# Fetching every expert row of both tables with one request, and summing all rows on TensorE

### Which function is being tuned?

```python
def peer_ffn(h, wq, subkeys, u_tab, v_tab):
...
    def block(args):
        tb, ib, gb = args
        act = jax.nn.gelu(jnp.einsum('phkd,pd->phk', u_tab[ib], tb)) * gb
        return jnp.einsum('phk,phkd->pd', act, v_tab[ib])
```

### What was edited?

All 512 rows are fetched as the last 256 were, with one request for both tables. There are 8 buffers of 8 KB until row 208 and 11 from there, since the other three hold something else until then. A buffer is asked for again when TensorE has summed the row in it. The sum follows four ticks behind the dot for all rows, activations are made for two rows at a time, and TensorE sums every row; VectorE's own sum is gone (`ADD_ROWS` is 0). No dot is done ahead of its tick any more, and the ticks at which two rows were taken are gone.

```diff
-ADD_ROWS, ADD_LAG, ADD_FLUSH, ADD_FROM = 80, 13, 95, ROWS
+ADD_ROWS, ADD_LAG, ADD_FLUSH, ADD_FROM = 0, 13, -1, ROWS
...
-V_FROM, V_SLOTS = 208, 14
-
-
-F_FROM, F_SLOTS = 2 * EXPERTS, 11
+V_SLOTS = 14
+
+
 F_ACT, F_DIAG, F_ADD, F_SUM, F_END = 2, 3, 3, 4, 3
-HALF_FROM = 222
-
-
-def old_ticks(k):
-
-    if k < HALF_FROM:
-        return (k,)
-    return tuple(x for x in (2 * k - HALF_FROM, 2 * k - HALF_FROM + 1) if x < F_FROM + TILE_LAG + 5)
-
-
-def rows_at(k, old_lag, lag):
-
-    return [x - old_lag for x in old_ticks(k) if x - old_lag < F_FROM] + [k - lag] * (k - lag >= F_FROM)
-
-
-def group_no(u):
-
-    return u // AGROUP if u < F_FROM else F_FROM // AGROUP + (u - F_FROM) // 2
-
-
-def groups_at(k, old_lag, lag):
-
-    return [(g, AGROUP if g < F_FROM else 2) for g in rows_at(k, old_lag, lag) if 0 <= g < ROWS and g % (AGROUP if g < F_FROM else 2) == 0]
+F_SLOTS, F_WIDE, F_MORE = 8, 208, 11
+
+
+def row_at(k, lag):
+
+    return [k - lag] * (0 <= k - lag < ROWS)
+
+
+def both_slot(u):
+
+    return u % F_SLOTS if u < F_WIDE else (u - F_WIDE) % F_MORE
+
+
+def both_before(u):
+
+    if u < F_WIDE + F_SLOTS:
+        return u - F_SLOTS
+    return u - F_MORE if u >= F_WIDE + F_MORE else None
 
 
 def both_landed(u):
 
-    i, n = (u - F_FROM) % F_SLOTS, 16 * ((u - F_FROM) // F_SLOTS + 1)
-    if i < ERING:
-        return f"u_landed{i}", 16 * F_FROM // ERING + n
-    return f"v_landed{i - 4}", 16 * sum(v_slot(x) // 2 == i - 4 for x in range(F_FROM)) + n
-
-
-def v_slot(v):
-
-    return v % ERING if v < V_FROM else (ERING + v - V_FROM) % V_SLOTS
-
-
-def v_before(v):
-
-    if v < V_FROM:
-        return v - ERING
-    return v - V_SLOTS if v >= V_FROM + V_SLOTS - ERING else None
-
-
-def v_landings(v):
-
-    return 32 * (1 + sum(1 for x in range(v % 2, v, 2) if v_slot(x) == v_slot(v)))
+    i = both_slot(u)
+    return f"u_landed{i}" if i < ERING else f"v_landed{i - ERING}", 16 * sum(both_slot(x) == i for x in range(u + 1))
...
-EARLY = {("qkv", 10): 4, ("gn", 4): 3, ("vtok", 0): 5, ("sa", 0): 2, ("sa", 2): 1, ("on", 0): 6, ("w2", 0): 3, ("w2", 1): 1, ("w2", 2): 1,
-         ("w2", 4): 1, ("w2", 6): 1, ("xscore", 0): 6}
-
-
-def first_table_rows():
-
-    at_tick, at_step, tick_of, u = [], {}, {}, 0
-    for k in range(ROWS + TILE_LAG + 5):
-        at_tick.append(range(u, min(u + 1, 2 * EXPERTS if k < 2 * EXPERTS else ROWS)))
-        u = max(u, at_tick[-1].stop)
-        tick_of.update((x, k) for x in at_tick[-1])
-        for s in SIDE.get(k, ()):
-            at_step[s] = range(u, u + EARLY.get(s, 0))
-            u = at_step[s].stop
-            tick_of.update((x, k) for x in at_step[s])
-    return at_tick, at_step, tick_of
-
-
-U_ROWS, U_EARLY, U_TICK = first_table_rows()
...
-        if U_TICK[32 * u] == k + lead:
+        if 32 * u == k + lead:
...
-        v_row = [at(10240 + s * D, D) for s in range(ERING)] + [at(2048 + s * D, D) for s in range(2)] + [ring[:, 3, s * D:(s + 1) * D] for s in range(4)]
...
-        u_row = [ring[:, (0, 1)[s // 4], s % 4 * D:(s % 4 + 1) * D] for s in range(ERING)]
         both_rows = [ring[:, s // 2, 2 * D * (s % 2):2 * D * (s % 2 + 1)] for s in range(4)]
         both_rows += [at(10240 + 2 * D * s, 2 * D) for s in range(4)] + [at(2048, 2 * D)] + [ring[:, 3, 2 * D * s:2 * D * (s + 1)] for s in range(2)]
 
         def u_part(u):
 
-            return u_row[u % ERING] if u < F_FROM else both_rows[(u - F_FROM) % F_SLOTS][:, 0:D]
+            return both_rows[both_slot(u)][:, 0:D]
 
         def v_part(v):
 
-            return v_row[v_slot(v)] if v < F_FROM else both_rows[(v - F_FROM) % F_SLOTS][:, D:2 * D]
+            return both_rows[both_slot(v)][:, D:2 * D]
...
-            def first_table_row(u):
-                if u % 32 == 0:
-                    pool.wait_ge(S("peer_idx"), u // 32 + 1)
-                if u >= ERING:
-                    pool.wait_ge(S("u_used"), u - ERING + 1)
-                else:
-                    filled(pool, ticket0[f"pq0_{4 * (u // 4) + 3}"])
-                pool.indirect_dma_start(u_row[u % ERING], None, I["peer_u_2"][0],
-                                        bass.IndirectOffsetOnAxis(idxs[:, u // EXPERTS, u % EXPERTS:u % EXPERTS + 1], 0))\
-                    .then_inc(S(f"u_landed{u % ERING}"), 16)
-
             def both_tables_row(u):
 
-                i = u - F_FROM
-                if i == 0:
+                before = both_before(u)
+                if u == 0:
                     pool.wait_ge(S("rows_kept"), F_KEPT)
                 if u % 32 == 0:
                     pool.wait_ge(S("peer_idx"), u // 32 + 1)
-                if i < 4:
-                    pool.wait_ge(S("u_used"), F_FROM - ERING + 2 * i + 2)
-                elif i < F_SLOTS:
-                    pool.wait_ge(S("v_used"), rows_summed(F_FROM - V_SLOTS + 2 * (i - 4) + 2))
-                elif added(u - F_SLOTS):
-                    pool.wait_ge(S("v_added"), rows_added(u - F_SLOTS + 1))
+                if before is None:
+                    filled(pool, ticket0["psc7"])
+                    emptied(pool, ticket0["xout1_7"])
+                elif before >= 0 and added(before):
+                    pool.wait_ge(S("v_added"), rows_added(before + 1))
+                elif before >= 0:
+                    pool.wait_ge(S("v_used"), rows_summed(before + 1))
+                elif u < 4:
+                    filled(pool, ticket0[f"pq0_{4 * (u // 2) + 3}"])
                 else:
-                    pool.wait_ge(S("v_used"), rows_summed(u - F_SLOTS + 1))
-                pool.indirect_dma_start(both_rows[i % F_SLOTS], None, expert_rows,
+                    pool.wait_ge(S("kv_moved"), 32)
+                pool.indirect_dma_start(both_rows[both_slot(u)], None, expert_rows,
                                         bass.IndirectOffsetOnAxis(idxs[:, u // EXPERTS, u % EXPERTS:u % EXPERTS + 1], 0))\
                     .then_inc(S(both_landed(u)[0]), 16)
 
-            for k in TICKS:
-                for u in U_ROWS[k]:
-                    if u < F_FROM:
-                        first_table_row(u)
-                    else:
-                        both_tables_row(u)
-                for v in rows_at(k, V_LAG, ROWS + F_FROM):
-                    if v < 0:
-                        continue
-                    before = v_before(v)
-                    if before is None:
-                        filled(pool, ticket0["psc7"])
-                        emptied(pool, ticket0["xout1_7"])
-                    elif added(before):
-                        pool.wait_ge(S("v_added"), rows_added(before + 1))
-                    elif before >= 0:
-                        pool.wait_ge(S("v_used"), rows_summed(before + 1))
-                    elif v == 0:
-                        pool.wait_ge(S("kv_moved"), 32)
-                    pool.indirect_dma_start(v_row[v_slot(v)], None, I["peer_v_2"][0],
-                                            bass.IndirectOffsetOnAxis(idxs[:, v // EXPERTS, v % EXPERTS:v % EXPERTS + 1], 0))\
-                        .then_inc(S(f"v_landed{v_slot(v) // 2}"), 16)
-                for s in SIDE.get(k, ()):
-                    for u in U_EARLY[s]:
-                        first_table_row(u)
+            for u in range(ROWS):
+                both_tables_row(u)
...
-                for g, w in groups_at(k, AGROUP, 2):
-                    act.wait_ge(S("u_used"), g + w)
-                    act.activation(gelus[:, g % 16:g % 16 + w], dots[:, g % 64:g % 64 + w], ACT.Gelu_apprx_tanh).then_inc(S("gelus_ready"), 1)
-                for d in [x for x in rows_at(k, DIAG_LAG, ROWS) if x < F_FROM] + [k - F_DIAG, k - F_DIAG + 1] * (k - F_DIAG >= F_FROM and k % 2):
+                for g in row_at(k, 2):
+                    if g % 2 == 0:
+                        act.wait_ge(S("u_used"), g + 2)
+                        act.activation(gelus[:, g % 16:g % 16 + 2], dots[:, g % 64:g % 64 + 2], ACT.Gelu_apprx_tanh).then_inc(S("gelus_ready"), 1)
+                for d in (k - F_DIAG, k - F_DIAG + 1) if k % 2 else ():
                     if not 0 <= d < ROWS or added(d):
                         continue
-                    act.wait_ge(S("acts_ready"), group_no(d) + 1)
+                    act.wait_ge(S("acts_ready"), d // 2 + 1)
                     if d >= V_SLOTS and not added(d - V_SLOTS):
                         act.wait_ge(S("v_used"), rows_summed(d - V_SLOTS + 1))
                     act.activation(diag[:, d % V_SLOTS, :], eye2, ACT.Copy, scale=acts[:, d % (AGROUP * ACT_GROUPS):d % (AGROUP * ACT_GROUPS) + 1]).then_inc(S("diag_ready"), 1)
...
-                if u < F_FROM:
-                    dve.wait_ge(S(f"u_landed{u % ERING}"), 16 * (u // ERING + 1))
-                else:
-                    dve.wait_ge(S(both_landed(u)[0]), both_landed(u)[1])
+                dve.wait_ge(S(both_landed(u)[0]), both_landed(u)[1])
...
-                for u in U_ROWS[k]:
+                for u in row_at(k, 0):
                     row_product(u)
```

(41 more changed lines are left out.)

### What did one profiled run look like?

The page is one execution under the profiler, slowest core; times in us unless marked ns, Lnnn a source line. Parts: engine busy times, 40 slices in busy tenths (PEclk is TensorE's granted clock), DMA queues, the critical chain, the costliest instruction groups (busy, mean ns, idle before and its releaser), DMA issues.

```text
span 3891.2 us, 47383 instructions
## 1 busy us (share of the span) xinstructions
PE 3402.1 (87%) x17847; PEld 2214.1 (57%) x17847; DVE 1984.3 (51%) x4549; ACT 939.9 (24%) x2133; POOL 1109.7 (29%) x1281
## 2 busy tenths in 40 slices
PE   7999999999999999899989999998677897655555
PEld 4566545555555578788878887765455544111111
DVE  3341263733222388211363257787778436676764
ACT  4452043200000222110342221125423222212212
POOL 1000003352233100000000136654647663333432
PEclk9999999999999999999999999999788999777877
DMA  4439985997884333699322369998869999999998
GB/s 181 152 131 325 327 266 145 311 312 226 255 244 152 139 127 123 221 384 326 114 87 85 125 260 408 412 393 309 304 238 381 412 380 395 421 421 392 421 421 341
DMA packets 337277, 1076.49 MB, mean 277 GB/s; under 512 B 22728, under 2 KB 101013, under 8 KB 292149
## 3 DMA queue, kind: packets, MB, share of 16 engines
q1 hardware_dynamic: 222688, 508.04, 38.2%
q0 software_dynamic: 113968, 565.16, 36.9%
q10 hardware_dynamic: 420, 0.62, 0.1%
HBM read 1045.43 MB, written 236.98 MB: 330 GB/s over the span
## 4 chain that ended last, share of the span: by engine, by line
PE 66%; DVE 14%; DMA 10%; ACT 5%; issue 4%; POOL 1%; another core or an unknown queue 1%; SPq 0%; DVEq 0%; ACTq 0%; POOLq 0%
PE bank L1005 23%; PE bank L3270 9%; PE bank L3496 5%; DMA arena<-expert_rows,arena 4%; DMA ring<-expert_rows,arena 4%; PE bank L3237 4%; DVE ring L2769 3%; PE bank L3003 3%; PE bank L3069 2%; PE bank L3200 1%; DVE arena L2769 1%; PE bank L745 1%; DVE arena L2663 1%; PE bank L2995 1%; PE bank L2973 1%
## 5 line engine op out<-in xcount | busy, mean ns | idle before, releaser
L3496 PE MATMUL bank<-arena 64*64 64x512 f32 x2520 | 398.9, 702 | 147.0 <-ACT arena L2044 120.6
L1005 PE MATMUL bank<-hT,ring 128*128 128x256 f32 (+1 forms) x1536 | 443.7, 451 | 2.1 <-ACT hT L888 1.7
L1005 PE MATMUL bank<-arena,ring 128*128 128x256 f32 (+1 forms) x1536 | 442.1, 450 | 0.0
L1005 PEld LDWEIGHTS bank<-hT,ring 128*128 128x128 f32 x1536 | 291.1, 190 | 153.4 <-issue 120.2
L1005 PEld LDWEIGHTS bank<-arena,ring 128*128 128x128 f32 x1536 | 291.8, 190 | 148.9 <-issue 121.5
L3270 PE MATMUL bank<-hT,ring 128*128 128x256 f32 x1536 | 361.3, 393 | 16.5 <-DVE hT L2485 10.2
L3496 PE MATMUL bank<-ring,arena 64*64 64x512 f32 x1256 | 240.7, 783 | 134.5 <-ACT arena L2044 131.3
L3270 PEld LDWEIGHTS bank<-hT,ring 128*128 128x128 f32 x1536 | 297.1, 197 | 83.0 <-issue 35.2
L1521 POOL DMA_INDIRECT ring<-in_peer_u,arena x256 | 281.8, 1101 | 214.6 <-DVE ring L2769 98.5
L2769 DVE SCALAR_TENSOR_TENSOR ring<-ring,xT 128x1024 f32<-128x1024 f32 x256 | 309.4, 1221 | 31.6 <-DMA ring<-in_peer_u,arena 29.9
L1563 POOL DMA_INDIRECT arena<-in_peer_v,arena x240 | 270.9, 1129 | 176.5 <-issue 57.8
(11 more groups left out here) (609 smaller groups left out, 5346.4 us busy)
## 6 DMA issues: line engine op xcount, KB each, us to landing
expert_rows<-in_peer_u SPq DMA_DIRECT2D x32, 2048.0 KB, 19.9
expert_rows<-in_peer_v SPq DMA_DIRECT2D x32, 2048.0 KB, 21.8
ring<-in_mlp_w SPq DMA_DIRECT2D x32, 2048.0 KB, 11.4
ring<-in_ada_w SPq DMA_DIRECT2D x24, 2048.0 KB, 10.5
late_weights<-in_mlp_w SPq DMA_DIRECT2D x32, 1024.0 KB, 14.6
ring<-late_weights SPq DMA_DIRECT2D x32, 1024.0 KB
ring<-weights_kept SPq DMA_DIRECT2D x32, 1024.0 KB
s_store<-arena POOLq DMA_DIRECT2D x8, 2816.0 KB, 9.8
```

Source lines behind the costliest of these rows:

```text
L1005: last = pe.matmul(bank[:, 0:hi - lo], w[:, k, m * P:(m + 1) * P], x[:, k, lo:hi], start=(k == 0), stop=(k == 7))
L3496: last = pe.matmul(banks[2 * r + n][QUADS[r if y == 0 else 1 - r], :], diag[QUADS[r], (v + y) % V_SLOTS, :], v_part(v + y)[QUADS[r], 512 * ...
```

### How long did it take before?

| | us |
|---|---|
| time, median of 3 runs (3860.63 to 3866.1) | 3864.22 |
| the profiled execution, its own time | 3893.29 |
| span of the profiled execution | 3891.2 |
| TensorE busy (matmul) | 3402.1 |
| VectorE busy | 1984.3 |
| ScalarE busy | 939.9 |
| GpSimd busy | 1109.7 |

### Faster or slower?

New time over old: 1.0257, so slower.

| | median, us | lowest to highest | runs |
|---|---|---|---|
| before | 3862.43 | 3859.78 to 3866.1 | 4 |
| after | 3961.85 | 3960.45 to 3962.99 | 4 |

The ratio of after to before is 1.0257, with a 95% interval of 1.0239 to 1.0274: the change makes the kernel 99 us slower.

The account below looks back on a forecast made before the run. TensorE and the DMA engines both bound it up to 2520 us, then a chain of waits through projections, dots and row sums to 3141 us; 32 - 25 - 10 + 15 = +12 us gave 3876 us, range 3805 to 3950 us.

Parts of the forecast that it names:

- TensorE's 40 added sums: First 256 rows: TensorE sums 40 more rows, 37.6 us where it is full; 32 us counted as added.
- VectorE's dots no longer done ahead: Chain of waits, 2520 to 3140 us: dots are 12.6%, 78 us; 25 us of that counted as gained.
- One request for both tables: First 256 rows: rows move at 404 GB/s or more, against 398, and a pause goes; 10 us counted as gained.
- The tight loop: First 256 rows: eight slots held until the sum, requests only four rows ahead of their dot; 15 us counted as added.

### Why was the prediction wrong?

The change made the kernel slower, the side that the prediction gave its largest chance, but by 99 us (3862.43 to 3961.85 us) where it forecast 12, and outside its range of 3805 to 3950 us. The main cause is not one: the runs show three costs of the same order, TensorE's added sums (24 to 30 us), rows no longer fetched ahead of their tick (18 us), and engines that must hand each row on within a tick or none (34 us up to the 216th tick, in kernels that fetch half the bytes), and the trace shows a fourth, at the turn from the second to the third tile of tokens (23 us). A tick is a step of the count that all engines walk through, with one row due in each; between the rows, up to about tick 250, stand the side steps, the rest of the second block's work for half of the tokens. In time, the changed kernel loses 38 us by tick 80, 21 more by tick 216, 20 more by tick 256 and 23 more by tick 272, and wins 4 back.

**TensorE's 40 added sums: 32 us forecast.** The step was right. With these sums alone moved to TensorE in the old kernel, that kernel went from 3866.62 to 3893.27 us, 27 us; with VectorE's own sum put back into the changed kernel, it went from 3961.85 to 3938.01 us, 24 us (30 us by the ratios to the old kernel timed beside each). The cost arises where TensorE is full: in the first 80 ticks it is busy 322.19 of 326 us after, 284.16 of 288 us before. With VectorE's sum put back these ticks took 33 us less, of which 24 us were left at the end.

**VectorE's dots no longer done ahead: a gain of 25 us forecast.** This step failed in sign. Such dots did stand in the way of the side steps: with 28 of the 34 of them taken out of the old kernel, ticks 80 to 216 took 14 us less. But a dot done ahead also sets its buffer free and lets the next row be requested, and so it moves bytes while the side steps leave the DMA engines room. Without them ticks 216 to 256 took 123.7 us in place of 89.1, with the DMA engines full, and that kernel was 18 us slower in all (3884.13 against 3866.62 us). The prediction read a third of the dots' share of the chain of waits (12.6%, 78 us) as time to be had, and left out what those dots fetched. At tick 216 the changed kernel is ten rows of both tables behind the old one in its requests, by an estimate 10.5 MB or 25 us at the 421 GB/s of the 40 ticks that follow, and these took 20 us longer.

**One request for both tables: a gain of 10 us forecast.** This step is not borne out: no run took the single request by itself, and none shows a gain of time. What went are TensorE's waits for the second table's rows, 25.7 us of its matmuls between ticks 80 and 216, but waits for ScalarE came in their place. Up to tick 216 the transfers do not set the pace after the change. With the first 256 rows cut to the first table's 4 KB those 216 ticks took 900.1 us, against 899.1 us, with the DMA engines' share down from 0.94 to 0.68 in the first 80 ticks. Behind tick 216 the transfers are full and carry what was not fetched before: there the halved bytes gave 24 us back.

**The tight loop: 15 us forecast, for rows that land late.** The prediction saw a stall coming and named the wrong one. VectorE waited for rows to land 16.6 us in 899 us, and with half the bytes the kernel was no faster up to there. What was tight is the way of a row through the engines: VectorE makes the dot, ScalarE its gelu, VectorE multiplies by the gate, ScalarE scales a small identity matrix with the product, and TensorE sums the row through that matrix. Before the change the gate was applied five ticks behind the gelu, and the scaled identity made three ticks ahead of the sum; after it, in the same tick and one tick ahead. Each engine does its ticks in order, with side steps between the rows, so a side step that is late on ScalarE now holds up TensorE at once: the waits of TensorE's matmuls for ScalarE ahead of row sums between ticks 80 and 216 grew from 11.4 to 49.4 us. In kernels that fetched only the first table's 4 KB of every row, so that 14 buffers suffice for a sum ten ticks behind the dot, ten ticks alone gave 5 us up to tick 216, against a sum four ticks behind; ten ticks with four of them between gelu and gate and three between identity and sum gave 34 us, and cut those waits to 3.4 us (48.4 us with ten ticks alone); the two hops were not tried apart. This was tried only without the second table's bytes, since with eight buffers of both rows there is no room for such a lag; what the distances cost with both tables' bytes stays an inference.

**Not foreseen at all: the end of a tile.** Between ticks 256 and 272 the changed kernel lost 23 us (58.3 against 35.4 us). With two requests and a lag of 13 the second tile was finished after its dots had ended and before the third tile's began, with eleven requests for the third tile already out. Now the finish falls between the rows. VectorE in the changed kernel, by the timeline (start, us, engine, line, instruction, idle before it and what ended that):

```profile
3302.71 0.16 DVE L2736 TENSOR_TENSOR rstd<-rstd,arena 128x2 f32<-128x2 f32 x1 [2.38 <-ACT rstd L1961]
3302.79 2.12 DVE L2670 TENSOR_TENSOR arena<-bank,arena 64x512 f32<-64x512 f32 x3
...
3321.16 0.16 DVE L2736 TENSOR_TENSOR rstd<-rstd,arena 128x2 f32<-128x2 f32 x1 [11.02 <-ACT rstd L1961]
```

And TensorE there, in the same view:

```profile
3305.86 4.01 PE L3401 MATMUL bank<-ident,xT 128*64 128x128 f32 x32 [6.98 <-DVE arena L2670]
3309.79 3.66 PE L3413 MATMUL bank<-arena 64*64 64x512 f32 x32
3313.39 3.72 PE L3189 MATMUL bank<-hT,ring 128*128 128x256 f32 x16
```

TensorE can start the third tile's sums (L3401) only when VectorE has read the second tile's (L2670), and VectorE then waits 11.02 us for the gelu of ScalarE, which stands behind a projection of TensorE (L3189). From 3287 to 3310 us TensorE sums no row, so no buffer comes free, and GpSimd waits 22.2 us with a request. Late rows have a part too: the chain of waits stands until 3294 us, the first 12 us of the stretch, at a row that was requested before it:

```profile
3275.23 18.87 DMA arena<-expert_rows,arena
```

But the bytes are not what makes the stretch long: in the three kernels that fetched 4 KB of every row it took 55.7, 52.0 and 51.6 us, with the DMA engines at a share of 0.53 to 0.55. No run took the finish of the tile alone; that it is the cause is read from the trace.

**A rival that proved small: ScalarE's table loads.** Gelu for two rows instead of four brought 59 table loads in ticks 80 to 136 against 42, each 1.28 us, which looks like 22 of the 31 us lost there. The Trainium skill, "ScalarE: Activation LUTs", section "Table sets: the hidden batching unit", says to group calls by table set; in these runs grouping is worth little. With gelu for two rows as the only change to the old kernel there were 55 loads, those ticks took 7 us more in the profiled execution, and the time went from 3864.23 to 3866.27 us, a ratio of 1.0007 (0.9997 to 1.0017). With half the bytes and those longer hops, gelu for four rows in place of two took 6 us off those ticks, with 43 loads in place of 57. The changed kernel itself was not run with gelu for four rows.

The costs of 24 to 30, 18, 34 and 23 us make 99 to 105 us, against the 99 us measured, but they were measured in different kernels and overlap at the stretch behind tick 216, so the sum is a check on their size and not a proof that nothing else is there.

### What carries over to other kernels?

Work that lies on the chain of waits and also sets a buffer free has two prices: what it delays now, and the transfers that it starts; count the bytes requested by a fixed landmark in both kernels before calling its removal a gain. When two loads are joined into one, the one used late holds its buffer from the time that the one used early is needed, and the distance between stages that in-order engines live on is paid in larger buffers. Test a distance between neighbouring stages, not only the lag from first to last: a longer lag of which one hop stays at a single tick gained 5 us here, and room at the hops 34 us.

### What did the runs show of the hardware?

Halving the bytes of 256 gathered rows, which took the DMA engines from 0.94 to 0.68 of their time and from 366 to 234 GB/s, left the pace of 80 ticks as it was (325.9 and 327.1 us), in which TensorE was busy 322.19 and 323.19 us. A table load of ScalarE took 1283 ns each time in these traces. The Trainium skill, "ScalarE activation tables: per-element evaluation and per-set limits", section "What a function is on this engine", puts two functions of different sets one load of 1283 ns apart, and the trace agrees; yet with gelu for two rows in the old kernel the whole trace has 167 of them in place of 148, 24 us more of ScalarE, and the kernel took 2 us longer by the medians, which the interval does not tell from none (ratio 1.0007, 0.9997 to 1.0017).
